# Identity multiplies on TensorE at the phase edges of a two-layer linear-attention trunk

**Trace summary.** The page is one execution under the profiler, slowest core; times in us unless marked ns, Lnnn a source line. Parts: engine busy times, 40 slices in busy tenths (PEclk is TensorE's granted clock), DMA queues, the critical chain, the costliest instruction groups (busy, mean ns, idle before and its releaser), DMA issues. The chain is left out here.

```text
span 1768.0 us, 31295 instructions
## 1 busy us (share of the span) xinstructions
PE 1608.0 (91%) x11168; PEld 1454.0 (82%) x11168; DVE 975.3 (55%) x2118; ACT 607.0 (34%) x1411; POOL 181.7 (10%) x384
## 2 busy tenths in 40 slices
PE   6999999995999999798889998999999999978798
PEld 2789898985999999798779987878878888866798
DVE  1665565563665765525465553767557657653622
ACT  2523232321222232424543432344443443432421
POOL 1000000000000000001000000112312312311000
PEclk8999999997999999899889898999999999998899
DMA  9434252505243332324313231211111111010223
GB/s 304 109 104 114 72 150 63 144 6 117 63 131 90 89 107 71 86 82 133 77 32 78 77 80 31 75 41 51 40 40 50 40 40 50 5 66 1 83 84 108
DMA packets 195255, 140.85 MB, mean 80 GB/s; under 512 B 18332, under 2 KB 178584, under 8 KB 194916
## 3 DMA queue, kind: packets, MB, share of 16 engines
q1 hardware_dynamic: 177772, 130.16, 25.8%
q10 hardware_dynamic: 17400, 9.60, 1.9%
HBM read 128.58 MB, written 11.15 MB: 79 GB/s over the span
## 5 line engine op out<-in xcount | busy, mean ns | idle before, releaser
L166 PE MATMUL bank<-hT,w_high 128*128 128x288 f32 x1152 | 367.8, 319 | 25.4 <-ACT retention_qkT_raw L1162 9.6
L167 PE MATMUL bank<-hT,w_low 128*128 128x288 f32 x1152 | 348.2, 302 | 0.0
L168 PE MATMUL bank<-hT,w_high 128*128 128x288 f32 x1152 | 347.6, 302 | 0.0
L166 PEld LDWEIGHTS bank<-hT,w_high 128*128 128x128 f32 x1152 | 225.1, 195 | 39.4 <-issue 10.5
L167 PEld LDWEIGHTS bank<-hT,w_low 128*128 128x128 f32 x1152 | 225.5, 196 | 0.0
L168 PEld LDWEIGHTS bank<-hT,w_high 128*128 128x128 f32 x1152 | 224.9, 195 | 0.0
L166 PE MATMUL bank<-output_w_split,gT_high 128*128 128x256 f32 x512 | 145.1, 283 | 3.5 <-DVE gT_low L2433 3.5
L168 PE MATMUL bank<-output_w_split,gT_high 128*128 128x256 f32 x512 | 144.5, 282 | 0.0
L167 PE MATMUL bank<-output_w_split,gT_low 128*128 128x256 f32 x512 | 143.8, 281 | 0.0
L166 PEld LDWEIGHTS bank<-output_w_split,gT_high 128*128 128x128 f32 x512 | 97.3, 190 | 3.9 <-DVE gT_low L2433 3.7
L167 PEld LDWEIGHTS bank<-output_w_split,gT_low 128*128 128x128 f32 x512 | 97.9, 191 | 0.0
(11 more groups left out here) (456 smaller groups left out, 3615.7 us busy)
## 6 DMA issues: line engine op xcount, KB each, us to landing
x<-in_w_in_even SPq DMA_DIRECT2D x72, 512.0 KB, 5.0
x<-in_w_in_odd SPq DMA_DIRECT2D x56, 512.0 KB, 4.4
x<-in_w_ada SPq DMA_DIRECT2D x32, 256.0 KB, 4.3
front_w_ada<-in_w_ada SPq DMA_DIRECT2D x6, 1024.0 KB, 14.9
output_w_raw<-in_w_out_even SPq DMA_DIRECT2D x12, 512.0 KB, 3.4
output_w_raw<-in_w_out_odd SPq DMA_DIRECT2D x12, 512.0 KB, 3.5
gdn_E<-G_rows SPq DMA_DIRECT2D x8, 576.0 KB, 4.8
gT<-in_w_ada SPq DMA_DIRECT2D x16, 256.0 KB, 4.4
```

The lines of the kernel that those rows point to most:

```text
L166: pe.matmul(out, w[0], x[1], start=first, stop=False)
L167: pe.matmul(out, w[1], x[0], start=False, stop=False)
L168: return pe.matmul(out, w[0], x[0], start=False, stop=last)
```

**Starting point.**

| | before |
|---|---|
| time, median of 3 | 1769.35 us |
| time of the profiled execution | 1769.78 us |
| span of the profiled execution | 1768.0 us |
| mean granted TensorE clock | 0.953 |
| PE busy | 1608.0 us (91%) |
| PEld busy | 1454.0 us (82%) |
| DVE busy | 975.3 us (55%) |
| ACT busy | 607.0 us (34%) |
| POOL busy | 181.7 us (10%) |

**Task.**

```python
for l in range(2):
    shift, scale, gate = split(silu(c) @ w_ada[l] + b_ada[l])
    h = rmsnorm(x, g_pre[l]) * (1 + scale) + shift
    p = split(h @ w_in[l])                    # q, k, v, gates of both kinds of heads
    if l == 0:
        o = concat(mlstm_chunked(...), retention_chunked(...))
    else:
        o = concat(gla_chunked(...), gdn_chunked(...))
    y = (head_rmsnorm(o) * g_head * silu(z)) @ w_out[l]
    x = x + gate * rmsnorm(y, g_post[l])
return x, states...
```

**Modification.**

`Phase` gets the memory table as an argument in five of the six phases (not the last), and at its end TensorE multiplies the identity by itself into a bank: 8 times after the semaphores are cleared and before the barrier, and 10 times after the barrier. Multiplies of the same kind are put ahead of the last `turn_g` of the three `heads` phases (12 for mLSTM, 8 for retention, 9 for GLA) and of the GDN phase (9), 5 behind that of the `heads` phases, and 8 ahead of GLA's first turn. Nothing reads their results.

```diff
     def __exit__(self, *exc):
         if exc[0] is None:
             self.nc.clear_and_free_semaphores([s.sem for s in self.counters])
+            if self.busy:
+                keep_busy(self.nc.tensor, self.busy, self.busy["ps"][4], 8)
             self.nc.all_engine_barrier()
+            if self.busy:
+                keep_busy(self.nc.tensor, self.busy, self.busy["ps"][4], 10)
         self.ctx.close()
...
+def keep_busy(pe, M, bank, n):
+
+    for _ in range(n):
+        pe.matmul(bank[:, 0:P], M.c("ident"), M.c("ident"), start=True, stop=True)
...
                 if kind == "A":
                     front.pe(pe)
+                if kind == "C":
+                    keep_busy(pe, M, PS[4], 8)
                 turn(0, None)
                 if kind == "C":
                     chain.pe_columns(pe)
                 with pe.Fori(1, H) as h:
                     turn(h, h - 1)
+                keep_busy(pe, M, PS[4], {"A": 24, "B": 16, "C": 18}[kind] // 2)
                 turn_g(H - 1, T - 1)
+                keep_busy(pe, M, PS[4], 5)
...
                 pe_turn(pe, H - 1, None, H - 2)
+                keep_busy(pe, M, PS[0], 9)
                 turn_g(pe, H - 1, T - 1)
...
-    with Phase(nc, f"output{l}") as ph:
+    with Phase(nc, f"output{l}", busy=M if l == 0 else None) as ph:
```

More of the change, by code:

```diff
@@ L119, with __init__ @@
 class Phase:
-    def __init__(self, nc, name, first=0):
-        self.nc, self.name, self.first, self.ctx, self.counters = nc, name, first, ExitStack(), []
+    def __init__(self, nc, name, first=0, busy=None):
+        self.nc, self.name, self.first, self.ctx, self.counters, self.busy = nc, name, first, ExitStack(), [], busy
     def __enter__(self):
@@ L843, in heads @@
     PS = M["ps"]
-    with Phase(nc, {"A": "mlstm", "B": "retention", "C": "gla"}[kind], first=1) as ph:
+    with Phase(nc, {"A": "mlstm", "B": "retention", "C": "gla"}[kind], first=1, busy=M) as ph:
         sb, sig = ph.sb, ph.counter
@@ L1484, in conv_cols @@
         return slice(t * P, (t + 1) * P) if t < PT else slice(S0, S0 + DEC)
-    with Phase(nc, "gdn", first=1) as ph:
+    with Phase(nc, "gdn", first=1, busy=M) as ph:
         sb, sig = ph.sb, ph.counter
```

**Estimate beforehand.** TensorE, busy 91% of the span, was taken to carry the kernel. From 1769.35 us, 6.5 us of faster phase beginnings came off and 2.5 us of barrier lateness went on: about 1765 us, between 1759.5 and 1770.0.

**Effect.** Change in run time: +0.38%.

The changed kernel took 1773.74 us, the median of 14 runs (1768.47 to 1777.90), against 1767.15 us for the kernel before in 14 runs (1763.31 to 1771.38). The ratio is 1.0038, with a 95% interval of 1.0027 to 1.0049: about 6.6 us slower. On a second chip the same kernel gave 1.0031 (1.0020 to 1.0042), 1777.23 us against 1771.14 us. The kernel before differs by chip (1767.15, 1772.87 and 1771.14 us on the three that were used), and its only trace comes from the first; so times are compared on one chip and ratios across chips.

What follows compares the result with a forecast made beforehand.

Steps and rivals of the forecast that it cites:

- the 18 multiplies at a phase's end: Between phases: about 4.0 us of multiplies nearly fill TensorE's 4.94 us wait, so the next phase mostly begins at full clock.
- The barrier's price: At five phase edges: the 10 multiplies behind the barrier make TensorE late, 0.5 us each, 2.5 us lost.
- The multiplies ahead of a phase's last transposes: At phase ends: these added multiplies fit into existing waits, so no cost was counted.
- The gain of 6.5 us: Beginnings of GLA, GDN and the last output phase at full clock: 2.5 + 2.5 + 1.5 us saved.
- GLA was to give 2.5 us: GLA's beginning: its first 5.2 us ran at clock 0.50; the full clock saves some 2.5 us.
- The last output phase was to give 1.5 us: Its first 4.4 us ran at half clock; 1.5 us rather than 2.2, since ScalarE and VectorE are full there.
- The first output phase was counted as 0: At 730 us it stands still while VectorE and ScalarE work, so a faster beginning gains 0.
- Retention was judged rightly: Retention's beginning: it soon stops for weight loads, so a faster start only lengthens that wait; gain 0.
- The way to slower that was named: Bursts don't hold the clock: 0.44 us a multiply, over 3 us per edge, about 1780 us; slower had chance 0.13.

**Why the prediction was wrong.**

**The main cause of the loss.** The 8 multiplies between the clearing of the semaphores and the barrier make TensorE the last engine at that barrier, and all others wait for it. The stretch took 0.71 to 0.90 us before at four of the five edges between phases, and 2.32 us with the 8 at the full clock. With the 8 left out the kernel took 1.0009 times the time of before (0.9999 to 1.0019), against 1.0038 (1.0027 to 1.0049) with all multiplies; with 16 in place of the 8 it took 1.0052 (1.0035 to 1.0069). On one chip, side by side, the kernel that has only the multiplies inside the phases took 1775.17 us; with the 8 added, and nothing else, it took 1779.13 us, 4.0 us more (10 of the 12 runs of the one lie below all 6 of the other). With the 10 behind the barrier added instead it took 1775.35 us. At the beginnings of the first output phase, GLA, GDN and the last output phase together, VectorE waits 7.4 us longer than before in the first trace of the change and 8.9 us in the second, which is from another chip.

**The step that failed: the 18 multiplies at a phase's end (8 ahead of the barrier, 10 behind it), about 4.0 us, were set against the 4.94 us in which TensorE waited between mLSTM and retention.** That gap between two phases was taken as one room. It is three: up to the barrier at the end of the engines' programs, from there to the one behind the clearing, and from there to the next phase's own. A burst has to fit its own room, and the 8 (2.02 us) stand in one of 0.7 to 0.9 us (1.5 us after mLSTM). The Trainium skill ("PSUM — Partial Sum Buffer", Engine vs sequencer instructions) says that an increment on a drain instruction waits until the engine is wholly idle. The traces agree as far as they show it: TensorE's drain at this barrier took 0.01 us before and 1.98 us (the median of the first trace) with the 8 ahead of it, and its next burst begins 0.30 us after the last of the 8 has ended at four of the five edges.

**The barrier's price was mis-sized and put at the wrong burst.** The prediction gave 2.5 us to five edges for the 10 behind the barrier, and nothing to the 8. VectorE's added waits are 7.4 and 8.9 us at four edges, and the longer stretch with the 8 is 6.1 and 7.6 us of them. The 10 hold up a barrier only where the next phase has one of its own (2.8 us ahead of GLA where 1.9 us passed before); with them left out the ratio was 1.0033 (1.0022 to 1.0045), the same as with them.

**The multiplies ahead of a phase's last transposes were said to fit into waits.** Not everywhere. In the first trace of the change the 9 at GLA's end took 3.80 us, at half the clock for a part, and VectorE waited 1.78 us for the transposes behind them instead of 0.58 us. In the second trace it waited no longer than before. With the multiplies inside the phases alone these waits at four phase ends sum to 3.63 us against 1.20 us before; that kernel's ratio was 1.0014 (1.0002 to 1.0026).

**The gain of 6.5 us was right for GDN alone.** Windows of GDN's first projection (busy us of PE, PEld, DVE, ACT and POOL, then the granted clock, DMA share and GB/s), before and in the first trace of the change:

```profile
1093.65:1099.60 5.95, 5.95 (x26) 5.95 (x27) 0.04 (x1) 0.00 (x0) 0.00 (x0) 0.54 0.68 179
```

```profile
1094.00:1097.50 3.50, 3.50 (x26) 3.50 (x27) 0.05 (x1) 0.00 (x0) 0.00 (x0) 1.00 0.57 151
```

The same 26 matmuls take 2.45 us less, as predicted (2.5 us). GLA was to give 2.5 us as well: from VectorE's first instruction to ScalarE's first copy of the values this took 24.90 us before and 23.52 and 24.11 us after, 0.8 to 1.4 us less. The last output phase was to give 1.5 us: from VectorE's first instruction to ScalarE's first norm sum it took 8.87 us before and 8.67 us in both traces, 0.2 us less; VectorE and ScalarE are busy for all of a 2 us window there before and after, which suggests that they pace it. The first output phase was counted as 0, and by the same measure, up to ScalarE's third norm sum, gave 4.2 us in one trace and 0.7 us in the other. The beginnings are all that these figures cover. So the gains sum to 8.2 us in one trace and 4.1 us in the other, against 7.4 and 8.9 us lost there: only the second trace, the one near the median, shows a loss by this sum.

**Retention was judged rightly: a faster beginning was to be worth nothing.** TensorE began there 12.5 us after VectorE's last eviction of mLSTM in the first trace of the change, instead of 4.4 us; but ScalarE's fourth copy of a retention projection came 31.5 us after that eviction, and 31.4 us before, since the DMA of the value weights comes between them.

**The way to slower that was named** had the bursts run at 0.44 us a multiply and nothing gained, 1780 us (over 3 us at five edges would by itself have been over 1784 us). It is seen in part: in the second trace the 8 took 3.50 us at one edge, and with the multiplies inside the phases left out they took 3.4 to 3.8 us at four of the edges, at a ratio of 1.0050 (1.0037 to 1.0063). But the loss stands at the full clock too.

**What stays open.** The executions of the change range over 9 us on one chip. A part of the spread may be the clock inside GDN's loop, which fell twice in the second trace and never in the first (3.4 us). Whether the change makes such stretches likelier isn't shown, but it is a rival for a part of the loss: TensorE's clock fell to 0.50 inside GDN's loop in four of the five traces with multiplies between the clearing and the barrier (with the 10 left out at 1128 and 1258 us, say) and in none of the three traces without them. Nor is it shown why 16 instead of 8 cost only 3.2 us more, where VectorE's waits grew by 5.7 us. Nor is it shown why the kernel doesn't become faster with the 8 left out: the 10 ran at half the clock at two edges there (4.10 and 4.52 us instead of 2.47), but it is one trace.

The Trainium skill ("TensorE: Matmul & The Clock Gate", Terms) puts the price of the low clock at about the time spent there times the share of pulses held back, a half. By that an estimate from the mean clocks, 0.953 before and 0.967 in the second trace, is 83 us against 59 us, 24 us less. The runs don't bear it out, and the measurement decides: the time rose. By the traces' clock records the low time fell from 169 to 119 us, but of these 50 us TensorE had stood idle in some 33, where a faster clock saves nothing. At GDN, where 26 matmuls stood in the low time, the saving was 2.45 us. By the same rule an estimate from the clock of 0.54 over 5.95 us is 2.7 us, so there the trace agrees.

**What to carry to other kernels.**

Work put into an idle stretch to hold the clock up must fit between the two barriers or waits that enclose it, not into the stretch's sum: look for the engine that arrives last with and without it. Price the burst at the low clock as well, for that is where it runs when it comes too late. And count a faster beginning only where the next wait ends on TensorE; where loads or another engine pace the phase, it comes back as idle time.

**What was not expected of the hardware.**

- Ahead of retention the next phase's barrier opened late in every trace with a burst at the phase's end: from the barrier behind the clearing to that one 8.55 and 9.14 us passed in the two traces of the change, 6.12 us without the 8, 5.13 us without the 10, and 1.72 us before and with the multiplies inside the phases alone. TensorE had ended its last multiply 6.24 us before its first projection in the first trace, so the burst itself isn't the wait; its drain at that barrier still ended last, 7 us and more after every other engine had come. Ahead of GLA and GDN it was 2.8 us. The cause isn't shown.
- A clock that is 1.00 in GDN's loop in one execution fell to 0.5 for two stretches in another of the same kernel, with TensorE busy over 9 of 10 us in the windows around them.
